# A hybrid mixer and expert layer: repeated bias products ahead of the first gather, separate PSUM banks for the first two expert blocks, norms per tile

## Chip, cores and metric

One core of a Trainium2 chip runs the whole program in one launch. The metric is the time of one execution on the device in microseconds (us). Runs are compared by their median; one execution is profiled, and every row shown comes from it.

## What is computed

576 tokens (a prompt of 512 and 64 sample tokens) of width 1024 go through one layer, all in float32. Cut to what matters:

```
xn   = rmsnorm(x) * g_mix ;  proj = xn @ w_in            # 512 pool columns, 2 x 512 conv columns
h    = x + concat(pool_mix(proj), conv_mix(proj)) @ w_out
hn   = rmsnorm(h) * g_moe ;  logits = hn @ w_router + b_router    # top 4 of 32 experts
for each block of up to 128 rows of one expert e:
    gu  = rows @ w_gate_up[e] + b_gate_up[e]             # 1024 -> 2 x 1024
    hdn = (clip(up, +-7) + 1) * silu'(min(gate, 7))
    y   = hdn @ w_down[e] + b_down[e]                    # 1024 -> 1024
out  = rmsnorm(h + sum over the 4 choices of gate * y)
```

## The kernel before

The engines run programs of their own, written out by hand, with semaphores between them: SP issues the weight loads, POOL (GpSimd) the gathers and scatters, ScalarE (ACT), VectorE (DVE) and TensorE (PE) compute. x lies in five tiles of 128 rows (the fifth has 64).

Opening. SP issues the five tiles of x (L316), six small vectors into `vec_rows` (L318) and then `w_in` in chunks of two transfers (L326). ScalarE squares each tile as it lands (L467, summing along the row) and takes one square root of all five sums at the end (L470). VectorE turns the roots into five diagonal matrices `diag` (L681), and TensorE turns and scales x with them (L1052), eight products of 128 columns per tile; VectorE empties them into `xnT` (L688). Ahead of that, TensorE turns the vectors (L1031) and VectorE copies them (L676): both wait until all six have landed. Then come 16 small turnings of states (L1060 to L1065) and the input projection (L1085).

Experts. After the mixer and the router, each expert is one block, and the rare further blocks of an expert with over 128 rows come behind the 32. A block's rows are gathered by POOL into `row_buf` (L430), turned by TensorE into PSUM (`turn_x`, L1254), and split on ScalarE and VectorE in a rounded part and a remainder (`x_high` L582, `x_low` L948). The weights come in chunks of 1 MB, eight per block for gate and up, four for down, into a ring of eight; ScalarE rounds each (`high`, L534), VectorE takes the remainder (`low_part`, L795), both into buffers of four. TensorE makes three products per weight (L1269): high by high, high by low, low by high. 48 of them make four gate and up chunks, or four down chunks. `sel_cur` times `bias` adds the expert's bias first (L1279 for gate and up, L1298 for down). `swiglu` on VectorE (L960 to L964, with `silu` on ScalarE, L591) makes the hidden values in `up_s`, TensorE turns them (`turn_h`, L1262), and they are split in the same way (L586, L953). PSUM has eight banks: turnings in 0 and 1, down in 2 and 3, gate in 4 and 5, up in 6 and 7.

Blocks 0 and 1 are written out ahead of the loop, which then runs 15 times over two blocks; the last block's down product stands behind it. While block 0 runs, VectorE also computes the slot tables of all later blocks (`slots`, `tables`, `slot_tables`), for which TensorE makes `slot_numbers` (L1243) ahead of its fourth chunk. Ahead of the loop TensorE's order is: bias 0, turn x 0, gate and up 0, turn x 1, bias 1, gate and up 1 (with the turning of block 0's hidden values ahead of its third chunk), turn x 2, down 0, turn hidden 1. Bias 1 waits until block 0's clamps have emptied banks 4 to 7 and until `sel_cur` of block 1 is written, which VectorE does last.

End. After the last down product ScalarE copies the result (`result`, L598), POOL scatters it, SP loads the four choices of every token back (L383), and they are summed and normed.

## Time and profile before

| | us |
|---|---|
| median of 3 runs | 1458.86 (1457.34 to 1459.01) |
| the profiled execution | 1460.4 |
| its span, first to last instruction | 1458.3 |
| TensorE busy | 1386.1 |
| VectorE busy | 1264.3 |
| ScalarE busy | 919.1 |

TensorE is busy for 95% of the span. Busy time does not tell which wait ends last: that is read from the chain of waits, which goes back from the last instruction to what released each step. The granted clock is TensorE's, as a share of full speed: 1.00 is 2.4 GHz and 0.50 is 1.2 GHz.

### The profile page before, as it was taken

The page shows a single profiled execution, that of the slowest core. Times are in us where ns is not written, and L with a number is a line of the kernel's source. Part 1 is how long each engine was busy: PE and PEld are TensorE (multiplying, and loading weights), DVE is VectorE, ACT ScalarE, POOL GpSimd, SP SyncE. Part 2 cuts the span into 40 slices and gives each one's busy share as a digit, 9 for nine tenths or more (in the row PEclk, how much of TensorE's full clock was granted, in tenths as well). Part 3 has the DMA queues.
Part 4 walks back from the last instruction along what each step waited for, and adds up shares of the span by engine and source line. Part 5 has one row for each costly group of instructions (what it writes and reads, how often), then busy time and mean ns, then how long its engine had stood idle before and what let it go on. Part 6 is the DMA issues. An engine that isn't in the chain of part 4 may idle for free.

```text
span 1458.3 us, 18364 instructions
## 1 busy us (share of the span) xinstructions
PE 1386.1 (95%) x6254; PEld 1107.5 (76%) x6254; DVE 1264.3 (87%) x1014; ACT 919.1 (63%) x659; POOL 196.7 (13%) x98
## 2 busy tenths in 40 slices
PE   5999997899999999999999999999999999999964
PEld 5775454688888888888888888888888888888851
DVE  2789858799999999999999999999999999999947
ACT  3002153577777777777777777777777777777732
POOL 1000000101111111111111111111111111111100
PEclk9999997899999999999999999999999999999987
DMA  9303014879999999999998999999999999999818
GB/s 303 112 0 120 6 51 184 348 292 371 370 365 373 368 369 373 366 361 371 374 376 356 376 364 369 359 375 366 365 367 371 365 363 375 366 368 371 333 44 311
DMA packets 100783, 452.73 MB, mean 310 GB/s; under 512 B 13114, under 2 KB 25946, under 8 KB 66763
## 3 DMA queue, kind: packets, MB, share of 16 engines
q1 hardware_dynamic: 89120, 426.39, 74.8%
q0 software_dynamic: 9776, 19.70, 3.6%
q10 hardware_dynamic: 1867, 6.38, 1.2%
q8 instruction: 12, 0.20, 0.1%
q14 instruction: 8, 0.07, 0.0%
HBM read 446.30 MB, written 22.33 MB: 321 GB/s over the span
## 4 chain that ended last, share of the span: by engine, by line
PE 92%; DVE 3%; issue 2%; DMA 2%; ACT 1%; SPq 0%; DVEq 0%; POOLq 0%; ACTq 0%
PE ps L1269 70%; PE ps L1085 6%; PE ps L1112 5%; PE ps L1279 2%; PE ps L1254 2%; PE ps L1262 2%; PE ps L1298 1%; PE ps L1052 1%; DMA h<-in_x_sample_dram 1%; DVE w_lo L795 1%; DMA ring<-choice_rows_dram 1%; PE ps L1141 1%; DVE h L1015 1%; PE ps L1184 0%; PE ps L1340 0%
## 5 line engine op out<-in xcount | busy, mean ns | idle before, releaser
L795 DVE TENSOR_TENSOR w_lo<-ring,w_hi 128x2048 fp32r<-128x2048 f32 x192 | 435.5, 2289 | 41.5 <-ACT w_hi L534 40.1
L795 DVE TENSOR_TENSOR w_lo<-ring_more,w_hi 128x2048 fp32r<-128x2048 f32 x192 | 435.1, 2289 | 40.4 <-ACT w_hi L534 39.0
L534 ACT ACTIVATE w_hi<-ring_more 128x2048 fp32r<-128x2048 f32 x192 | 364.4, 1915 | 111.0 <-PE ps L1269 111.0
L534 ACT ACTIVATE w_hi<-ring 128x2048 fp32r<-128x2048 f32 x192 | 364.9, 1916 | 106.4 <-PE ps L1269 106.3
L1269 PE MATMUL ps<-w_hi,x_hi 128*128 128x512 f32 x1024 | 276.0, 392 | 2.9 <-DVE x_lo L948 2.4
L1269 PE MATMUL ps<-w_hi,x_lo 128*128 128x512 f32 x1024 | 274.6, 390 | 0.0
L1269 PE MATMUL ps<-w_lo,x_hi 128*128 128x512 f32 x1024 | 274.6, 390 | 0.0
L1269 PEld LDWEIGHTS ps<-w_hi,x_hi 128*128 128x128 f32 x1024 | 193.2, 189 | 44.2 <-DVE x_lo L948 2.8
L1269 PEld LDWEIGHTS ps<-w_lo,x_hi 128*128 128x128 f32 x1024 | 192.8, 188 | 40.3
L1269 PEld LDWEIGHTS ps<-w_hi,x_lo 128*128 128x128 f32 x1024 | 192.8, 188 | 40.2
L440 POOL DMA_INDIRECT choice_rows_dram<-y_sb,row_cur x32 | 90.0, 2814 | 939.0 <-issue 873.0
L1269 PE MATMUL ps<-w_hi,h_hi 128*128 128x512 f32 x512 | 158.4, 391 | 0.0
L1269 PE MATMUL ps<-w_lo,h_hi 128*128 128x512 f32 x512 | 158.3, 390 | 0.0
L1269 PE MATMUL ps<-w_hi,h_lo 128*128 128x512 f32 x512 | 158.0, 390 | 0.0
L1269 PEld LDWEIGHTS ps<-w_lo,h_hi 128*128 128x128 f32 x512 | 96.4, 188 | 20.5
L1269 PEld LDWEIGHTS ps<-w_hi,h_hi 128*128 128x128 f32 x512 | 96.4, 188 | 20.4
L1269 PEld LDWEIGHTS ps<-w_hi,h_lo 128*128 128x128 f32 x512 | 96.4, 188 | 20.3
L430 POOL DMA_INDIRECT row_bufs<-normed_rows_dram,idx_cur x34 | 97.4, 2866 | 92.9 <-DVE idx_cur L866 44.9
L1085 PE MATMUL ps<-mixT,ring 128*128 128x288 f32 x384 | 93.5, 406 | 1.5 <-issue 1.5
L1085 PEld LDWEIGHTS ps<-mixT,ring 128*128 128x128 f32 x384 | 72.8, 190 | 21.8 <-issue 1.9
L591 ACT ACTIVATE gate_s<-gate_s 128x1024 f32<-128x1024 f32 x32 | 33.9, 1060 | 80.1 <-DVE gate_s L960 80.1
L1112 PE MATMUL ps<-wout,mixT 128*128 128x512 f32 (+1 forms) x160 | 72.2, 606 | 3.5 <-issue 1.8
(227 smaller groups left out, 990.4 us busy)
## 6 DMA issues: line engine op xcount, KB each, us to landing
ring<-in_w_gate_up_dram SPq DMA_DIRECT2D x128, 1024.0 KB, 7.9
ring_more<-in_w_gate_up_dram SPq DMA_DIRECT2D x128, 1024.0 KB, 7.9
ring<-in_w_down_dram SPq DMA_DIRECT2D x64, 1024.0 KB, 6.6
ring_more<-in_w_down_dram SPq DMA_DIRECT2D x64, 1024.0 KB, 6.2
ring<-in_w_in_dram SPq DMA_DIRECT2D x12, 512.0 KB, 6.8
wout<-in_w_out_dram SPq DMA_DIRECT2D x1, 4096.0 KB, 15.8
ring<-choice_rows_dram SPq DMA_DIRECT2D x4, 1024.0 KB, 13.0
ring_more<-choice_rows_dram SPq DMA_DIRECT2D x4, 1024.0 KB, 15.8
```

The costliest lines, as they stand in the source:

```text
L430: g.indirect_dma_start(row_buf[b][:, :], None, normed_dram[:, :], bass.IndirectOffsetOnAxis(ap=idx_cur[b][:, 0:1], axis=0), bounds_check=T ...
L440: g.indirect_dma_start(rows_dram[:, :], bass.IndirectOffsetOnAxis(ap=row_cur[b][:, 0:1], axis=0), y_sb[b][:, :], None, bounds_check=TOP_K ...
L534: act.activation(out=w_hi[:, c0 % PARTS, :], in_=raw(c0), func=ACT.Copy).then_inc(s_hi, 1)
L591: act.activation(out=gate_s[:], in_=gate_s[:], func=ACT.Silu, scale=ALPHA).then_inc(s_act, 1)
L795: dve.tensor_tensor(w_lo[:, c0 % PARTS, :], raw(c0), w_hi[:, c0 % PARTS, :].bitcast(F32), ALU.subtract).then_inc(s_lo, 1)
L1015: dve.scalar_tensor_tensor(out=h[0:r, j, :], in0=choices(n)[:, k * D:(k + 1) * D], scalar=gates[0:r, j, k:k + 1], in1=h[0:r, j, :], op0=AL ...
L1085: last = pe.matmul(ps[:, b + 2 * a + n, 0:HT], lhsT=w[:, k, :], rhs=xnT[:, k, n * HT:(n + 1) * HT], start=k == 0, stop=k == K - 1)
L1112: last = pe.matmul(ps[0:r, b + n, :], lhsT=yT[:, k, j * P:j * P + r], rhs=wout[:, k, n * 512:(n + 1) * 512], start=k == k0, stop=k == k0 + ...
L1254: last = pe.transpose(ps[:, k // HALF, k % HALF * P:(k % HALF + 1) * P], row_buf[b][:, k * P:(k + 1) * P], ident[:])
L1262: last = pe.transpose(ps[:, k // HALF, k % HALF * P:(k % HALF + 1) * P], up_s[:, k * P:(k + 1) * P], ident[:])
L1269: last = pe.matmul(banks[:, n, :], lhsT=lhs, rhs=w[:, n * 512:(n + 1) * 512], start=False, stop=stop and lhs is lo)
L1279: pe.matmul(ps[:, 4 + n, :], lhsT=sel_cur[i0 % 2][:], rhs=bias[:, n * 512:(n + 1) * 512], start=True, stop=False)
```

## The change

- Opening: the six vectors are issued from ScalarE's queue in place of SP's. ScalarE first takes a square root whose result isn't used, then a square and a root for each tile as it lands. VectorE makes the diagonal of tile j+1 ahead of emptying tile j.
- Entry: once `sel_cur` of block 0 is there, TensorE makes block 0's four bias products three times over (12 products, overwritten afterwards), then turns x of block 0, then makes the bias products. Block 0's split x goes into `h_hi` and `h_lo`, so that block 1's x is turned ahead of block 0's fifth chunk, and split into `x_hi` and `x_lo`, while block 0 still runs. Block 1's gate and up use banks 0 to 3. The hidden values of block 0 are turned into banks 4 and 5, x of block 2 into 6 and 7. VectorE's order changes with it: selection, three chunks of block 1 and only then the clamps of block 0. For block 1 it clamps up (banks 2 and 3) before gate, ahead of down's last chunk, and down 0 waits for that clamp.
- In the loop the bias products also wait for x's remainder.
- End: the last down product uses banks 4 and 5, its bias waits only for the hidden values, and the split of the hidden values is made in two halves, ahead of VectorE's third down chunk.

The diff, cut to its core:

```diff
-            for v, r, a in ((g_mix, 0, 8), (g_moe, 8, 8), (pool_scale, 16, 4), (conv_b, 20, 4), (conv_ln_g, 24, 4), (conv_ln_b, 28, 4)):
-                sp.dma_start(vec_rows[r:r + a, :], v[0].rearrange("(k p) -> k p", p=P)).then_inc(s_vec, 16)
...
+            for v, r, a in ((g_mix, 0, 8), (g_moe, 8, 8), (pool_scale, 16, 4), (conv_b, 20, 4), (conv_ln_g, 24, 4), (conv_ln_b, 28, 4)):
+                act.dma_start(vec_rows[r:r + a, :], v[0].rearrange("(k p) -> k p", p=P)).then_inc(s_vec, 16)
             act.wait_ge(s_pad, 8)
+            act.activation(out=ss[:, 1, :], in_=ss[:, 0, :], func=ACT.Sqrt).then_inc(s_ss, 1)
+            act.wait_ge(s_ss, 1)
             for j in range(J):
+                r = rows[j]
                 act.wait_ge(s_x[j], 16)
-                act.activation(out=junk[j % 2][0:rows[j], :], in_=h[0:rows[j], j, :], func=ACT.Square,
-                               accum_out=ss[0:rows[j], 0, j:j + 1]).then_inc(s_ss, 1)
-                act.wait_ge(s_ss, j + 1)
-            act.activation(out=ss[:, 1, :], in_=ss[:, 0, :], func=ACT.Sqrt, scale=1.0 / D, bias=eps[:]).then_inc(s_ss, 1)
+                act.activation(out=junk[j % 2][0:r, :], in_=h[0:r, j, :], func=ACT.Square,
+                               accum_out=ss[0:r, 0, j:j + 1]).then_inc(s_ss, 1)
+                act.wait_ge(s_ss, 2 * j + 2)
+                act.activation(out=ss[0:r, 1, j:j + 1], in_=ss[0:r, 0, j:j + 1], func=ACT.Sqrt, scale=1.0 / D,
+                               bias=eps[0:r, :]).then_inc(s_ss, 1)
...
-            x_high(0, 0)
-            step(0, 0)
+            x_high(0, 0, dst=h_hi)
+            for c in range(PARTS, GU_CHUNKS):
+                high(c, 0)
+            x_high(1, 0)
+            for c in range(GU_CHUNKS, GU_CHUNKS + AHEAD):
+                high(c, 0)
+            silu(0, 0)
             act.wait_ge(s_tab, 1)
-            step(1, 0)
+            for k in range(AHEAD, GU_CHUNKS):
+                high(gu_chunk(1) + k, 0)
+                if k == GU_CHUNKS // 2 - 1:
+                    h_high(0, 0, src=psh0)
+            for m in range(DN_CHUNKS):
+                high(dn_chunk(0) + m, 0)
+            x_high(2, 0, src=psx2)
+            silu(1, 0)
...
+            act.wait_ge(s_thd, 2 * nit + 2)
+            for half in range(2):
+                ks = slice(HALF * half, HALF * half + HALF)
+                act.activation(out=h_hi[:, ks, :].rearrange("p k t -> p (k t)"), in_=ps[:, half, :], func=ACT.Copy,
+                               scale=1.0 / ALPHA).then_inc(s_end_hi, 1)
             result(0, nit)
-            h_high(1, nit)
...
-            dve.wait_ge(s_ss, J + 1)
-            link(dve.reciprocal(ss[:, 2, :], ss[:, 1, :]))
-            for j in range(J):
+
+            def scale_of(j):
+                dve.wait_ge(s_ss, 2 * j + 3)
+                link(dve.reciprocal(ss[:, 2, j:j + 1], ss[:, 1, j:j + 1]))
                 dve.tensor_scalar(diag[:, j, :], ident[:], ss[:, 2, j:j + 1], None, ALU.mult).then_inc(s_xr, 1)
+            scale_of(0)
             for j in range(J):
                 r = rows[j]
+                if j + 1 < J:
+                    scale_of(j + 1)
...
-            x_low(0, 0)
+            x_low(0, 0, dst=h_lo, hi=h_hi)
             slots()
             tables()
             slot_tables()
-            step(0, 0)
-            step(1, 0)
+            tokens(2, 0)
+            for c in range(PARTS, GU_CHUNKS):
+                low_part(c, 0)
+            x_low(1, 0)
+            select(1, 0)
+            for c in range(GU_CHUNKS, GU_CHUNKS + AHEAD):
+                low_part(c, 0)
+            swiglu(0, 0)
+            places(0, 0)
+            tokens(3, 0)
+            for k in range(AHEAD, GU_CHUNKS):
+                low_part(gu_chunk(1) + k, 0)
+                if k == GU_CHUNKS // 2 - 1:
+                    h_low(0, 0, src=psh0)
+            for m in range(DN_CHUNKS - 1):
+                low_part(dn_chunk(0) + m, 0)
+            dve.wait_ge(s_used, gu_chunk(1) + GU_CHUNKS)
+            clamp_up(src=psd)
+            clamp_gate(src=pst)
+            low_part(dn_chunk(0) + DN_CHUNKS - 1, 0)
+            hidden(1, 0)
+            x_low(2, 0, src=psx2)
+            select(2, 0)
+            places(1, 0)
...
-            for m in range(DN_CHUNKS - 1):
+            for m in range(2):
                 low_part(dn_chunk(1, last=True) + m, nit)
-            h_low(1, nit)
-            low_part(dn_chunk(1, last=True) + DN_CHUNKS - 1, nit)
+            for half in range(2):
+                ks = slice(HALF * half, HALF * half + HALF)
+                dve.wait_ge(s_end_hi, half + 1)
+                dve.scalar_tensor_tensor(out=h_lo[:, ks, :].rearrange("p k t -> p (k t)"), in0=ps[:, half, :], scalar=1.0 / ALPHA,
+                                         in1=h_hi[:, ks, :].bitcast(F32).rearrange("p k t -> p (k t)"),
+                                         op0=ALU.mult, op1=ALU.subtract).then_inc(s_end_lo, 1)
+            for m in range(2, DN_CHUNKS):
+                low_part(dn_chunk(1, last=True) + m, nit)
...
+            def gate_up_bias(i0, it, bank=4):
                 i = i0 + 2 * it
                 pe.wait_ge(s_sel, i + 1)
                 if i0:
+                    pe.wait_ge(s_x_lo, i + 1)
+                if i0 > 1:
                     pe.wait_ge(s_free, i)
                 for n in range(4):
-                    pe.matmul(ps[:, 4 + n, :], lhsT=sel_cur[i0 % 2][:], rhs=bias[:, n * 512:(n + 1) * 512], start=True, stop=False)
-
-            def gate_up(i0, it, between=None, at=2):
+                    pe.matmul(ps[:, bank + n, :], lhsT=sel_cur[i0 % 2][:], rhs=bias[:, n * 512:(n + 1) * 512], start=True, stop=False)
...
+                bank = 4 if last_block else 2
+                if last_block:
+                    pe.wait_ge(s_hdn, i + 1)
+                else:
+                    pe.wait_ge(s_h_lo, i + 1)
+                if i0 == 0:
+                    pe.wait_ge(s_free, 2)
+                elif not last_block:
                     pe.wait_ge(s_y, i)
                 for n in range(2):
...
+                    if last_block and k % HALF == 0:
+                        pe.wait_ge(s_end_lo, k // HALF + 1)
...
+            pe.wait_ge(s_sel, 1)
+            for n in range(12):
+                pe.matmul(ps[:, 4 + n % 4, :], lhsT=sel_cur[0][:], rhs=bias[:, n % 4 * 512:(n % 4 + 1) * 512], start=True, stop=True)
+            turn_x(0, 0)
             gate_up_bias(0, 0)
-            turn_x(0, 0)
-            gate_up(0, 0, between=slot_numbers, at=3)
-            turn_x(1, 0)
-            gate_up_bias(1, 0)
-            gate_up(1, 0, between=lambda: turn_h(0, 0))
-            turn_x(2, 0)
+            gate_up(0, 0, between={3: slot_numbers, 4: lambda: turn_x(1, 0)}, hi=h_hi, lo=h_lo)
+            gate_up_bias(1, 0, bank=0)
+            gate_up(1, 0, between={2: lambda: turn_h(0, 0, bank=4)}, bank=0)
+            turn_x(2, 0, bank=6)
             down(0, 0)
             turn_h(1, 0)
```

## Rows read from the trace of the kernel before

**Rows 1.** the page, the chain that ended last, its shares by engine

```profile
PE 92%; DVE 3%; issue 2%; DMA 2%; ACT 1%; SPq 0%; DVEq 0%; POOLq 0%; ACTq 0%
```

**Rows 2.** the chain in order of time, opening: start us, us, what

```profile
2.66 9.94 DMA h<-in_x_sample_dram
12.68 1.15 ACT xT L467 x2
...
16.12 11.68 PE ps L1052 x80
30.32 62.09 PE ps L1085 x256
```

**Rows 3.** the timeline, opening: start us, us, engine, line, operation [idle before <-releaser]

```profile
5.18 0.30 SPq L318 DMA_DIRECT2D vec_rows<-in_conv_ln_b_dram  x1
...
12.23 0.28 PE L1031 MATMUL ps<-ident,vec_rows 32*128 32x32 f32 x1 [12.23 <-DMA vec_rows<-in_conv_ln_b_dram]
...
15.14 0.30 ACT L470 ACTIVATE ss<-ss,eps 128x5 f32<-128x5 f32 x1
```

**Rows 4.** one transfer, conv_w (62 KB) on POOL's queue, issued at 3.57 us

```profile
DMA to landing us min/median/max: 7.1/7.1/7.1
```

**Rows 5.** one transfer, the third of w_in, issued at 7.0 us

```profile
DMA to landing us min/median/max: 12.8/12.8/12.8
```

**Rows 6.** groups by line, ScalarE's table loads (count, busy, mean ns, idle before)

```profile
L555 ACT ACT_TABLE_LOAD x1 | 1.3, 1283 | 0.0
```

**Rows 7.** the chain in order of time, entry and one later block

```profile
250.69 11.20 PE ps L1269 x36
...
310.91 10.91 PE ps L1269 x48
...
323.61 21.76 PE ps L1269 x96
```

**Rows 8.** the timeline, entry to the experts

```profile
242.42 2.04 PE L1279 MATMUL ps<-bias,sel_cur 128*128 128x512 f32 x4
...
246.34 1.97 PE L1254 MATMUL ps<-ident,row_bufs 128*128 128x128 f32 x8 [1.88 <-DMA row_bufs<-normed_rows_dram,idx_cur]
...
263.67 8.89 DVE L795 TENSOR_TENSOR w_lo<-ring_more,w_hi 128x2048 fp32r<-128x2048 f32 x4
...
284.18 2.07 PE L1279 MATMUL ps<-bias,sel_cur 128*128 128x512 f32 x4 [6.08 <-DVE sel_cur L944]
```

**Rows 9.** stretches of 1 us: us, PE, PEld, DVE, ACT, POOL busy, PEclk, DMA share, GB/s

```profile
256.00:257.00 1.00, 1.00 (x5) 0.83 (x4) 0.97 (x3) 0.73 (x1) 0.00 (x0) 0.71 1.09 459
...
280.00:281.00 1.00, 0.00 (x0) 0.00 (x0) 1.00 (x2) 0.99 (x2) 0.00 (x0) 0.73 1.03 422
...
287.00:288.00 1.00, 1.00 (x5) 0.80 (x4) 0.00 (x0) 0.00 (x0) 0.31 (x1) 0.85 0.82 86
...
1400.00:1401.00 1.00, 0.58 (x1) 0.50 (x2) 1.00 (x2) 0.00 (x0) 0.03 (x1) 0.52 0.27 99
```

**Rows 10.** the timeline, end of the last block

```profile
1395.45 1.03 PE L1262 MATMUL ps<-ident,up_s 128*128 128x128 f32 x8
...
1399.06 1.22 DVE L953 SCALAR_TENSOR_TENSOR h_lo<-ps,h_hi 128x1024 fp32r<-128x1024 f32 x1
...
1400.41 0.79 PE L1298 MATMUL ps<-bias,sel_cur 128*128 128x512 f32 x1 [3.93 <-DVE h_lo L953]
...
1413.50 1.02 ACT L598 ACTIVATE y_sb<-ps 128x1024 f32<-128x1024 f32 x1 [14.11 <-PE ps L1269]
```

**Rows 11.** the timeline, block 1's end and the loop's first bias

```profile
313.83 1.22 DVE L960 TENSOR_SCALAR gate_s<-ps 128x1024 f32<-128x1024 f32 x1
...
317.39 1.22 DVE L948 TENSOR_TENSOR x_lo<-ps,x_hi 128x1024 fp32r<-128x1024 f32 x1
...
318.52 0.22 DVE L944 CAST sel_cur<-selm 128x128 fp32r<-128x128 f32 x1
...
322.45 1.16 PE L1279 MATMUL ps<-bias,sel_cur 128*128 128x512 f32 x4
```

More of the change, by code:

```diff
@@ L107, in hybrid_moe_step @@
         pst = ps[:, 0:2, :].rearrange("p b n -> p (b n)")
+        psh0, psx2 = psg, psu
         with ExitStack() as mix:
@@ L300, in n_loops @@
             return eng.value_load(nit_i[0:1, 1:2], min_val=E // 2 - 1, max_val=(E + MAX_OVER) // 2 - 1)
-        def chunks_of(i0):
-            return range(PARTS, GU_CHUNKS + AHEAD) if i0 == 0 else range(AHEAD if i0 == 1 else 0, GU_CHUNKS)
         def raw(c0):
@@ L597, in result @@
                 act.wait_ge(s_used, dn_end(i0, last) + PER_LOOP * it)
-                act.activation(out=y_sb[i0 % 2][:], in_=psd, func=ACT.Copy).then_inc(s_y, 1)
+                act.activation(out=y_sb[i0 % 2][:], in_=psg if last else psd, func=ACT.Copy).then_inc(s_y, 1)
             def step(i0, it):
-                for k in chunks_of(i0):
+                for k in range(GU_CHUNKS):
                     high(gu_chunk(i0) + k, it)
                     if k == GU_CHUNKS // 2 - 1:
-                        if i0 >= 2:
-                            result(i0 - 2, it)
-                        if i0 >= 1:
-                            h_high(i0 - 1, it)
-                if i0 >= 1:
-                    for m in range(DN_CHUNKS):
-                        high(dn_chunk(i0 - 1) + m, it)
+                        result(i0 - 2, it)
+                        h_high(i0 - 1, it)
+                for m in range(DN_CHUNKS):
+                    high(dn_chunk(i0 - 1) + m, it)
                 x_high(i0 + 1, it)
                 silu(i0, it)
-            x_high(0, 0)
-            step(0, 0)
-            act.wait_ge(s_tab, 1)
-            step(1, 0)
+            x_high(0, 0, dst=h_hi)
[5 more added lines that the diff above has]
+            silu(0, 0)
+            act.wait_ge(s_tab, 1)
+            for k in range(AHEAD, GU_CHUNKS):
+                high(gu_chunk(1) + k, 0)
+                if k == GU_CHUNKS // 2 - 1:
+                    h_high(0, 0, src=psh0)
+            for m in range(DN_CHUNKS):
+                high(dn_chunk(0) + m, 0)
+            x_high(2, 0, src=psx2)
+            silu(1, 0)
             nit = n_loops(act)
@@ L964, in swiglu @@
                 dve.scalar_tensor_tensor(out=up_s[:], in0=up_s[:], scalar=1.0, in1=gate_s[:], op0=ALU.add, op1=ALU.mult).then_inc(s_hdn, 1)
+            def swiglu(i0, it):
+                dve.wait_ge(s_used, gu_chunk(i0) + GU_CHUNKS + PER_LOOP * it)
+                clamp_gate()
+                clamp_up()
+                hidden(i0, it)
             def step(i0, it):
                 tokens(i0 + 2, it)
-                for k in chunks_of(i0):
+                for k in range(GU_CHUNKS):
                     low_part(gu_chunk(i0) + k, it)
-                    if k == GU_CHUNKS // 2 - 1 and i0 >= 1:
+                    if k == GU_CHUNKS // 2 - 1:
                         h_low(i0 - 1, it)
-                if i0 >= 1:
-                    for m in range(DN_CHUNKS):
-                        low_part(dn_chunk(i0 - 1) + m, it)
+                for m in range(DN_CHUNKS):
+                    low_part(dn_chunk(i0 - 1) + m, it)
                 swiglu(i0, it)
@@ L1284, in gate_up @@
                 for k in range(K):
-                    if between is not None and k == at:
-                        between()
+                    if k in between:
+                        between[k]()
                     c = gu_chunk(i0) + k
                     pe.wait_ge(s_lo, c + 1 + PER_LOOP * it)
-                    last = product(ps[:, 4:8, :], x_hi[:, k, :], x_lo[:, k, :], w_hi[:, c % PARTS, :], w_lo[:, c % PARTS, :], k == K - 1)
+                    last = product(ps[:, bank:bank + 4, :], hi[:, k, :], lo[:, k, :], w_hi[:, c % PARTS, :], w_lo[:, c % PARTS, :], k == K - 1)
                     last.then_inc(s_used, 1)
@@ L1305, in down @@
                     part_of = slice(k % 2 * D, (k % 2 + 1) * D)
-                    last = product(ps[:, 2:4, :], h_hi[:, k, :], h_lo[:, k, :], w_hi[:, c % PARTS, part_of], w_lo[:, c % PARTS, part_of], k == KF - 1)
+                    last = product(ps[:, bank:bank + 2, :], h_hi[:, k, :], h_lo[:, k, :], w_hi[:, c % PARTS, part_of], w_lo[:, c % PARTS, part_of], k == KF - 1)
                     if k % 2:
```

41 lines of the change are left out of this document (21 added, 20 removed).

## The prediction

> **What bounds the kernel now.** I read the chain of waits first: nine tenths of it is TensorE [rows 1], so a change pays where TensorE waits, or runs slowly, on that chain. Three places are left to look for, and the chain in order of time gives them.
>
> The opening. The fifth tile of x is the last to land, at 2.66 + 9.94 = 12.6 us; ScalarE squares it, and only then takes one square root over all five tiles; the first scaled turning of x starts at 16.12 and the projection at 30.3 [rows 2]. Up to 16.12 TensorE does one small turning, of the vectors, at 12.23, when the last of them has landed [rows 3].
>
> The entry to the experts. TensorE waits for the first gather, turns x from 246.34, then waits for the split. Its first three chunks take 11.20 us from 250.69; eight chunks take 21.76 later, 2.72 each, so three are worth 8.16 [rows 7, 8]. The granted clock says why: it is raised in the stretch from 256, falls again in that from 280, when TensorE has stood since 278.1 (284.18 - 6.08), and is back in that from 287 [rows 8, 9]. Between the two blocks TensorE sits 6.08 us until block 1's selection is written [rows 8].
>
> The end. The last turning of the hidden values is at 1395.45; the remainder is subtracted only at 1399.06, behind three weight chunks on VectorE, and the last down product starts at 1400.41, clock at half, and its result is copied at 1413.50 [rows 9, 10].
>
> **The opening, part by part.** Between 16.12 and 30.32 TensorE does 14.2 us of work that the change keeps [rows 2]. So the projection comes earlier by as much as TensorE starts earlier, until another input is later. On ScalarE: six DMA issues moved from SP, at 0.30 us each there [rows 3], done by about 2.9 if ScalarE begins with SP, whose fifth issue is at 2.66 [rows 2] (an estimate); a table load of 1.28 [rows 6]; the added square root of 0.30; then square 1.15 [rows 2] and root 0.30 of tile 0, and the 0.68 that lie between the root's end and TensorE's start (15.44 to 16.12) [rows 2, 3]. That is 6.6, with handovers 6.9. The issues lie ahead of the table load on ScalarE, and the x tiles behind it; SP's weight loads are issued some 2 us earlier, into engines that are busy anyway.
>
> But VectorE needs the turned vectors first: the turning takes 0.28 [rows 3], the copy some 0.2, and then come the same 0.7, so TensorE starts about 1.2 after the last vector's landing. Before, it landed at 12.2, queued behind x. On a queue of its own no row shows it. The nearest is 62 KB of conv_w on POOL's queue, which took 7.1 us against the same x traffic [rows 4]: from an issue at 2.9 it would land at 10.0, TensorE would start at 11.2 and the gain be 4.9. At the other end ScalarE's 6.9 bounds it: 9.2. No better than before is 2.7 (12.2 + 1.2 against 16.12). I take a landing at 6.9, a start at 8.1 and a gain of **8.0**: the vectors are 4 KB and less and are issued while x is still being issued, where conv_w came behind all of it.
>
> The Trainium skill (DMA: Bandwidth & Descriptors, Queues, rings and completion order) says that each DMA engine goes round its queues a packet at a time; by that rule the vectors would overtake most of x, the landing would not bind, and the sum would have 9.2. The conv_w row does not look like it, so the value lies between.
>
> Nothing else is late by then: the fifth tile lands at 12.6, is ready at 14.8 and needs a fifth of 11.68; TensorE comes to it later, at about 17.5. The first weight chunk is two transfers; the third landed at 7.0 + 12.8 = 19.8 [rows 5], so the second was some 2 us earlier (an estimate), and TensorE wants it at 8.1 + 14.2 = 22.3. Per tile VectorE now waits for tile j+1's root before it empties tile j; that root is ready first in each case (tile 4 at 14.6, tile 3's products after 16). Behind the projection the chain is TensorE's or follows it, so the 8.0 stays.
>
> **The entry to the experts.** The 12 repeats start where the bias products start now, at 242.42 [rows 8]. Cold, four of these took 1.9 us from start to start, so 12 take 5.5 and end at 247.9; the rows give 3.1 us (284.18 to about 287.3) to 5.9 us (250.69 to about 256.6) of work before the clock rises [rows 7 to 9]. With a rise 3.1 us in they end at 246.7, with one 4.5 us in at 247.3. The gather lands at 246.3, so the repeats delay the turning by 0.3 to 1.6; but that turning, 1.97 cold, is 1.03 at full clock [rows 8, 10]. Block 0's first product then comes at 250.0 to 252.1; I take 251.0, 0.3 later than now, with block 0's bias products inside the wait for the split, at full clock.
>
> Three chunks at 2.72: 259.2. Slot numbers and tables took 1.8 from there to VectorE's fifth chunk (261.9 to 263.67): that now starts at 261.0, **2.7** early. From here VectorE sets the pace, by its own list: four chunks 8.9 (269.9); block 1's x remainder and selection 1.22 and 0.22 (271.3); three chunks 6.7 (278.0); clamps and hidden values 3.6 (281.6); one chunk, h's remainder and two small copies 3.5 (285.1); seven chunks 15.6 (300.7); clamp of block 1's up half 1.2 (301.9), with handovers 302.3, a chunk at 2.22 [rows 8, 11]. TensorE, beside it: block 0's other chunks from 263.5 to 274.4, bias 0.9, eight chunks 21.8, two turnings and about 1 us of waiting for the hidden values: 300. It then waits some 2.4 us for that clamp, since down uses the banks of block 1's up half: this is what is late next, in place of the 6.08. Down takes 11.5 from its bias: 313.8, against 310.91 + 10.91 = 321.8 now [rows 7]. That is 8.0; less 0.3 for a tail of handovers, **7.7**. Without the warm start it is 4, with the clamp's wait gone it would be 10.
>
> In the loop the bias products now wait for x's remainder too. That is written by 318.6 and the bias starts at 322.45 [rows 11], so it costs nothing while those 3.9 us hold.
>
> **The end.** The last down product gets its own banks, so its bias runs right behind the turning (end 1396.4), and h is split in halves, ahead of the third chunk on VectorE. A half costs about half of 1.22 on either engine: high half at 1397.0, remainder at 1397.7. Four chunks at full clock take 10.9 [rows 7]: 1408.6 against 1413.5. The pause is 1 us where it was 4, so the clock stays. ScalarE's copy of the other block's result stands behind the two halves, 1.1 us late, and the last weight chunk with it: ready at 1398.3 + 2 x 2.22 = 1402.8 or little later, where TensorE wants it at 1397.7 + 3 x 2.72 = 1405.9. **4.7**, with 3.5 if the clock falls all the same.
>
> **Sum.** 8.0 + 7.7 + 4.7 = 20.4 us. The profiled execution took 1460.4 (span 1458.3); the median of three is 1458.86, 0.1% below. From the profiled run 1440.0, from the median 1438.5.
>
> **Rivals.** First, the vectors land late, because x fills the DMA engines ahead of them: 4.9 or 2.7 in place of 8.0, 1441.6 to 1443.8. For it speaks the conv_w row, against it the size. Chance 0.22.
>
> Second, the repeats don't do what they are for: the clock is still at half at block 0's first chunk, as it is now, with a bias and a turning of 2 us each ahead of it. The turning is then 1.6 us later and cold, the chunks lose 3 again, and 7.7 becomes about 3.7: 1442.5. Against it: 12 repeats, the turning and the bias are over 8 us nearly without a pause, more than any rise in the rows needed. Chance 0.13.
>
> Third, alternating square and root on ScalarE reloads tables. Two loads of 1.28 more per tile would make each tile 4.1 us; the fifth would be ready near 26, and the opening would gain nothing: 1446.5. The same pair runs per tile from L552 and L555, and there one load stands for five tiles [rows 6], so 0.02. The Trainium skill (ScalarE: Activation LUTs, Table sets: the hidden batching unit) asks to finish one set's functions before another's; it also says that cheap functions are in every set, and the row agrees for square.
>
> Fourth, slower: the added wait in the loop binds. Should x's remainder come more than 3.9 us later in a block, TensorE stands, 30 times. It decides at 3.9 + 20.4/30 = 4.6 us; at 5 us later it costs 33 and gives 1471. VectorE's list in the loop is not changed, so 0.02.
>
> **How the numbers follow.** The forecast has 0.61. Its own ends: 9.2 + 9.3 + 5.2 = 23.7 gained (1435) and 6 + 6.5 + 4 = 16.5 (1442). Reaching to the first two rivals and the third's edge, the range is 1434 to 1446. A measurement of this kernel can tell about 0.2%, 2.9 us, from no change. Under 2.9 of gain needs the opening and the entry both to fail, or a bit of the fourth: 0.03; the fourth and the unseen on that side 0.03; faster 0.94.
>
> **What the profile would show.** Right: TensorE's first scaled turning near 8 and the projection near 22; one table load before the first square; granted clock at full at block 0's first chunk; no 6 us stall between the blocks but one of 2 to 3 before block 0's down bias; the last down product ending about 12 us after the last turning. The vectors' landing row settles the first rival, the clock in the 14 us after the first repeat the second, the waits in front of the loop's bias the fourth. The sum is wrong if the projection's start turns out bound by its weights, or VectorE's list has a wait that I did not see.

## The result, and the profile after

The changed kernel takes 1440.15 us (median of 4 runs, 1439.46 to 1442.63) against 1458.93 for the kernel before beside it: a ratio of 0.9875, 95% interval 0.9858 to 0.9892. Predicted were 1438.5, between 1434 and 1446. Its profiled execution took 1442.63, with a span of 1440.7 against 1458.3: 17.6 us less, where the sum had 20.4.

The page of the changed kernel, the chain that ended last, its shares by engine:

```profile
PE 91%; DVE 4%; DMA 2%; issue 1%; ACT 1%; ACTq 0%; SPq 0%; DVEq 0%; POOLq 0%
```

Beside [rows 1] about one hundredth of the span has moved from TensorE to VectorE: in the entry to the experts the chain now runs through VectorE's weight chunks, as the prediction's list had it. TensorE's busy time is the same (1386.0 us, 1386.1 before).

The chain of the changed kernel in order of time (start us, us, what), opening. It answers to [rows 2]:

```profile
2.79 5.44 DMA vec_rows<-in_conv_ln_b_dram
...
9.45 11.92 PE ps L1107 x80
...
23.90 62.09 PE ps L1140 x256
```

The chain now begins with the issues of the six vectors on ScalarE's queue; the last of them, issued at 2.79, landed at 8.23. TensorE starts at 9.45 (16.12 before), the projection at 23.90 (30.32): 6.4 us.

The same chain, entry to the experts, for [rows 7]:

```profile
234.11 5.46 PE ps L1380 x12
...
243.17 8.46 PE ps L1324 x36
...
253.50 8.81 DVE w_lo L814 x4
...
277.79 15.50 DVE w_lo L814 x7
293.29 1.15 DVE up_s L980
...
295.57 12.22 PE ps L1324 x48
```

Block 0's first three chunks take 8.46 us, not 11.20. From the fifth chunk (253.50) VectorE sets the pace, but for one step over TensorE and ScalarE (273.79 to 277.76), up to its clamp of block 1's up half.

The timeline of the changed kernel at two places of the entry (start us, us, engine, line, operation, in brackets the idle time before and what ended it), for [rows 8]:

```profile
239.36 1.44 PE L1309 MATMUL ps<-ident,row_bufs 128*128 128x128 f32 x8
...
294.57 1.00 PE L1361 MATMUL ps<-bias,sel_cur 128*128 128x512 f32 x2 [2.39 <-DVE up_s L980]
```

The 6.08 us stall in front of block 1's bias is gone; in its place are 2.39 us in front of block 0's down bias. Stretches of 1 us of the same kernel (columns as in [rows 9]; the granted clock is the first number behind the POOL column) show what that wait cost on top of itself:

```profile
239.00:240.00 1.00, 1.00 (x6) 0.80 (x5) 0.00 (x0) 0.00 (x0) 0.64 (x1) 0.50 0.60 205
240.00:241.00 1.00, 1.00 (x8) 0.96 (x8) 0.00 (x0) 0.16 (x1) 0.00 (x0) 0.91 1.00 418
294.00:295.00 1.00, 0.43 (x2) 0.35 (x3) 1.00 (x2) 0.23 (x1) 0.00 (x0) 0.90 1.01 426
295.00:296.00 1.00, 1.00 (x4) 0.81 (x3) 1.00 (x2) 0.41 (x1) 0.00 (x0) 0.50 1.05 442
...
298.00:299.00 1.00, 1.00 (x6) 0.83 (x5) 1.00 (x2) 0.00 (x0) 0.00 (x0) 0.90 0.99 418
```

The clock rises only at about 240.2, behind 12 repeats, and falls to half at about 294.8, behind the wait, until 298.2: down 0 takes 12.22 us where the same 48 products take 10.91 [rows 7].

The timeline of the changed kernel, end, for [rows 10]:

```profile
1381.43 1.03 PE L1317 MATMUL ps<-ident,up_s 128*128 128x128 f32 x8
1382.22 0.70 PE L1361 MATMUL ps<-bias,sel_cur 128*128 128x512 f32 x2
...
1383.95 0.73 PE L1324 MATMUL ps<-w_hi,h_hi 128*128 128x512 f32 x2 [1.03 <-DVE h_lo L1045]
...
1395.16 1.02 ACT L600 ACTIVATE y_sb<-ps 128x1024 f32<-128x1024 f32 x1 [8.85 <-PE ps L1324]
```

The pause is 1.03 us where it was 3.93, and from the last turning to the copy of the result it is 13.7 us where it was 18.05.

Cut at the same instructions, the 17.6 us lie here. The column "again" is a second profiled execution of the same kernel (below).

| stretch | before | after | gain | again, gain | predicted |
|---|---|---|---|---|---|
| start to the projection | 30.32 | 23.90 | 6.4 | 7.1 | 8.0 |
| projection to the last router product (`over_before`) | 211.89 | 210.00 | 1.9 | 0.6 | none |
| from there to block 1's turning of hidden values | 79.45 | 73.73 | 5.7 | 8.1 | 7.7 |
| from there to the last turning (the loop) | 1073.79 | 1073.80 | 0.0 | 0.0 | 0 |
| last turning to the copy of the result | 18.05 | 13.73 | 4.3 | 4.3 | 4.7 |
| copy to the end | 44.80 | 45.54 | -0.7 | -0.5 | 0 |
| sum | 1458.3 | 1440.7 | 17.6 | 19.7 | 20.4 |

### The profile page after: what moved, and what is told of

The parts are those of the page before. It is cut to its first block, busy times and chain, and to the rows that moved or that the text cites. A ratio compares the mean times of both kernels' runs of the same rounds, so it can differ in the third digit from the quotient of the medians.

```text
span 1440.7 us, 18408 instructions
## 1 busy us (share of the span) xinstructions
PE 1386.0 (96%) x6266; PEld 1109.5 (77%) x6266; DVE 1265.5 (88%) x1019; ACT 919.2 (64%) x664; POOL 193.1 (13%) x98
## 4 chain that ended last, share of the span: by engine, by line
PE 91%; DVE 4%; DMA 2%; issue 1%; ACT 1%; ACTq 0%; SPq 0%; DVEq 0%; POOLq 0%
PE ps L1324 70%; PE ps L1140 6%; PE ps L1167 5%; DVE w_lo L814 2%; PE ps L1317 2%; PE ps L1336 2%; PE ps L1309 2%; DMA ring<-choice_rows_dram 2%; PE ps L1361 1%; PE ps L1107 1%; PE ps L1239 1%; DVE h L1070 1%; PE ps L1196 1%; PE ps L1380 0%; DMA vec_rows<-in_conv_ln_b_dram 0%
## 5 line engine op out<-in xcount | busy, mean ns | idle before, releaser
L1324 PE MATMUL ps<-w_hi,x_hi 128*128 128x512 f32 x992 | 265.5, 390 | 0.0
L1324 PE MATMUL ps<-w_hi,x_lo 128*128 128x512 f32 x992 | 265.4, 390 | 0.0
L1324 PE MATMUL ps<-w_lo,x_hi 128*128 128x512 f32 x992 | 265.3, 390 | 0.0
L1324 PEld LDWEIGHTS ps<-w_lo,x_hi 128*128 128x128 f32 x992 | 186.4, 188 | 38.5
L1324 PEld LDWEIGHTS ps<-w_hi,x_lo 128*128 128x128 f32 x992 | 186.4, 188 | 38.5
L1324 PEld LDWEIGHTS ps<-w_hi,x_hi 128*128 128x128 f32 x992 | 186.2, 188 | 38.6 <-DVE w_lo L814 0.2
L1324 PE MATMUL ps<-w_hi,h_hi 128*128 128x512 f32 x544 | 167.8, 392 | 2.5 <-DVE h_lo L967 1.5
L1324 PE MATMUL ps<-w_lo,h_hi 128*128 128x512 f32 x544 | 167.1, 391 | 0.0
L1324 PE MATMUL ps<-w_hi,h_lo 128*128 128x512 f32 x544 | 167.0, 391 | 0.0
L1324 PEld LDWEIGHTS ps<-w_hi,h_hi 128*128 128x128 f32 x544 | 102.5, 189 | 24.7 <-DVE h_lo L967 1.9
```

What stands on the lines that cost most here:

```text
L1324: last = pe.matmul(banks[:, n, :], lhsT=lhs, rhs=w[:, n * 512:(n + 1) * 512], start=False, stop=stop and lhs is lo)
```

## The experiments

Twelve runs. The table has for each the ratio to the kernel before on the same chip, and from its profiled execution the landing of the last vector, the start of the projection, and the entry (third line of the table above). In vec_later and best no engine stands waiting for the vectors, and their landing is left out.

| run | ratio (95%) | landed | projection | entry |
|---|---|---|---|---|
| before | 1 | 12.2 | 30.32 | 79.45 |
| after | 0.9875 (0.9858 to 0.9892) | 8.2 | 23.90 | 73.73 |
| after_again | 0.9871 (0.9855 to 0.9887) | 7.9 | 23.22 | 71.31 |
| open_only | 0.9951 (0.9938 to 0.9964) | 10.6 | 25.41 | 79.37 |
| end_only | 0.9971 (0.9961 to 0.998) | 15.6 | 30.16 | 79.00 |
| vec_on_sp | 0.9915 (0.9902 to 0.9928) | 13.4 | 28.22 | 72.99 |
| vec_later | 0.9869 (0.9854 to 0.9885) | | 22.52 | 71.38 |
| no_repeats | 0.9873 (0.9859 to 0.9887) | 7.6 | 22.51 | 71.19 |
| bias_first | 0.9869 (0.9854 to 0.9884) | 7.4 | 22.49 | 75.57 |
| swap_only | 0.9983 (0.9974 to 0.9992) | 15.3 | 30.97 | 76.39 |
| repeats_old_order | 0.9997 (0.9987 to 1.0007) | 12.2 | 28.38 | 78.49 |
| clamp_early | 0.9847 (0.9834 to 0.9861) | 7.7 | 23.42 | 70.25 |
| clamp_no_repeats | 0.9864 (0.9847 to 0.9881) | 9.6 | 24.88 | 69.38 |
| best | 0.9854 (0.9839 to 0.9869) | | 22.56 | 69.40 |

### The opening: alone, with the vectors back on SP, and with their turning later

**open_only**, the kernel before with the opening of the change:

```diff
-                sp.dma_start(vec_rows[r:r + a, :], v[0].rearrange("(k p) -> k p", p=P)).then_inc(s_vec, 16)
...
+                act.dma_start(vec_rows[r:r + a, :], v[0].rearrange("(k p) -> k p", p=P)).then_inc(s_vec, 16)
...
+                act.activation(out=ss[0:r, 1, j:j + 1], in_=ss[0:r, 0, j:j + 1], func=ACT.Sqrt, scale=1.0 / D,
+                               bias=eps[0:r, :]).then_inc(s_ss, 1)
...
+                if j + 1 < J:
+                    scale_of(j + 1)
```

Expected:

> The kernel before with the opening part alone. In the changed kernel's trace the projection starts at 23.9 in place of 30.3 (6.4 us), and between there and the first bias products another 1.9 us went, where the kernel before had the clock at half from 133 to 137. Theory: the opening is worth 6.4, and the 1.9 is where a fall of the clock happens to come, not the change's; so 6.4 us faster, give or take 2 in one execution. Rival: the earlier start moves the work behind it too and the whole 8.3 belongs to it.

Measured: 1451.81 us, 7.4 us off 1459.2. Its chain in order of time, opening:

```profile
2.79 7.80 DMA vec_rows<-in_conv_ln_b_dram
...
11.81 11.07 PE ps L1059 x80
```

The same issue at 2.79 lands at 10.6 here. TensorE follows a landing by 1.2 us in each profile of this opening that waits for it, as predicted; what varies is the landing. Between projection and router this profile gains 0.6 us (211.25 against 211.89), so the rival's whole 8.3 doesn't belong to the opening.

**vec_on_sp**, the changed kernel with the vectors on SP behind x again:

```diff
-                act.dma_start(vec_rows[r:r + a, :], v[0].rearrange("(k p) -> k p", p=P)).then_inc(s_vec, 16)
...
+                sp.dma_start(vec_rows[r:r + a, :], v[0].rearrange("(k p) -> k p", p=P)).then_inc(s_vec, 16)
```

Expected:

> The changed kernel with the six vectors issued on SP behind x again. Theory: TensorE's start hangs on the last vector's landing (8.34 in the changed kernel), which goes back to 12.2: start at 13.3 in place of 9.45, 3.9 us slower than the changed kernel (1444.0). Rival: the norms per tile alone give the start, and the queue matters little: within 1 us of the changed kernel.

Measured: 1445.99 us, 5.8 above the changed kernel, 4.0 in the profiled spans (1444.7 and 1440.7), where 3.9 were expected. The chain:

```profile
5.74 7.68 DMA vec_rows<-in_conv_ln_b_dram
...
14.63 11.06 PE ps L1107 x80
```

The square and root per tile are still there, yet the projection begins at 28.22: of the opening's gain, 4.3 (28.22 to 23.90) hang on the queue in this pair of profiles and 2.1 (30.32 to 28.22) are left for the rest. The vectors bind in both. That the 2.1 belong to the square and root per tile is not shown: with the old opening, repeats_old_order too has its projection at 28.38.

**vec_later**, the changed kernel with the turning of the vectors behind the first two tiles of x on TensorE, and their copy behind two diagonals on VectorE (the diff shows TensorE's part):

```diff
-            pe.wait_ge(s_vec, 16 * 6)
-            pe.transpose(ps[:, 6, 0:32], vec_rows[:], ident[0:32, 0:32]).then_inc(s_tsmall, 1)
...
+                if j == 1:
+                    pe.wait_ge(s_vec, 16 * 6)
+                    pe.transpose(ps[:, 6, 0:32], vec_rows[:], ident[0:32, 0:32]).then_inc(s_tsmall, 1)
```

Expected:

> The changed kernel with the turning of the vectors behind the first two tiles of x on TensorE, and their copy behind two diagonals on VectorE. Theory: TensorE's start hangs on the vectors' landing (7.7 to 10.6 us in the traces); freed of it, it starts 0.7 after the first tile's root, at about 6.9, and the projection is 2 to 4.9 us earlier. With a landing near 8 the vectors are turned behind tile 1 without a wait: 2.5 us faster than the changed kernel (1437.6). Rival: TensorE then waits for later tiles (the fifth is ready at 15) or for the first weight chunk (18 or later): less than 1 us.

Measured: 1440.50 us, ratio 0.9869, nothing gained; the 2.5 us were a miss. TensorE's timeline:

```profile
6.81 5.24 PE L1106 MATMUL ps<-row_bufs,h 128*128 128x128 f32 x32 [6.81 <-DVE row_bufs L694]
11.99 0.24 PE L1111 MATMUL ps<-ident,vec_rows 32*128 32x32 f32 x1
14.23 1.94 PE L1106 MATMUL ps<-row_bufs,h 128*128 128x128 f32 x15 [2.00 <-DVE row_bufs L694]
```

TensorE does start at 6.81 (the prediction's bound from ScalarE was 6.9), but stands 2.00 us after the vectors: VectorE makes tile 2's diagonal only when it has copied the vectors and emptied tile 0. The projection comes at 22.52, no earlier than with a landing at 7.6 in no_repeats (22.51). Whether another order on VectorE would let the earlier start count, no run shows.

### The repeats and the order of turning and bias

**no_repeats**, the changed kernel without the 12 repeated products:

```diff
-            for n in range(12):
-                pe.matmul(ps[:, 4 + n % 4, :], lhsT=sel_cur[0][:], rhs=bias[:, n % 4 * 512:(n % 4 + 1) * 512], start=True, stop=True)
```

Expected:

> The changed kernel without the 12 repeats (their results are overwritten, so nothing of the computation is missing). Theory: the repeats buy the full clock at block 0's first chunk; without them the turning starts when the gather lands, 0.8 us earlier, but the first three chunks take some 11 us again in place of 8.46: about 1.7 us slower than the changed kernel (1441.9). Rival: the new order, in which the bias products follow the turning while x is split, is enough to raise the clock: the same or up to 0.8 faster than the changed kernel.

Measured: 1439.52 us, ratio 0.9873: the same as with them. My theory (the repeats buy the clock) fell, and the rival held. TensorE's timeline:

```profile
237.82 1.94 PE L1309 MATMUL ps<-ident,row_bufs 128*128 128x128 f32 x8 [3.84 <-DMA row_bufs<-normed_rows_dram,idx_cur]
239.41 2.05 PE L1336 MATMUL ps<-bias,sel_cur 128*128 128x512 f32 x4
242.13 1.20 PE L1324 MATMUL ps<-w_hi,h_hi 128*128 128x512 f32 x4 [0.67 <-DVE h_lo L967]
```

The turning and the bias are at half clock (1.94 and 2.05 us), one right behind the other, and with the first chunk the clock is up: the three chunks take 8.45 us, against 11.20 [rows 7]. From the last router product to block 0's first chunk it is 8.35 us, with the repeats 9.27 and, in after_again, 8.48.

**bias_first**, no_repeats with bias and turning in the order of the kernel before:

```diff
-            turn_x(0, 0)
             gate_up_bias(0, 0)
+            turn_x(0, 0)
```

Expected:

> The changed kernel without the repeats and with block 0's bias products ahead of the turning of x, as before the change. Without the repeats alone the kernel kept its time, and the first three chunks took 8.45 us. Theory now: what raises the clock is that turning and bias follow one another without a pause while x is split; with the bias ahead, TensorE pauses for the gather and for the split, the clock is at half at the first chunk, three chunks take 10 to 11.3 us, and the kernel is 1.5 to 2.8 us slower than without repeats (1441 to 1442.3). Rival: the chunks' clock owes nothing to this order (separate banks, earlier inputs): 1439.5 and 8.5 us.

Measured: 1441.36 us, within the 1441 to 1442.3 expected. Its chain:

```profile
242.11 11.35 PE ps L1324 x36
...
255.32 8.80 DVE w_lo L814 x4
...
296.39 1.19 PE ps L1361 x2
297.58 11.89 PE ps L1324 x48
```

The three chunks take 11.35 again and the entry is 75.6, 4.4 longer than in no_repeats: 2.9 for the chunks, and about 1.5 for a clock that fell in front of down 0 (1.19 for its bias and 11.89 for its products, against 0.70 and 10.91). The order decides the 2.9 in the profiles; the 1.5 is the clock in the later wait, taken up below. In the medians the loss does not show: 0.9869 (0.9854 to 0.9884) and 0.9873 (0.9859 to 0.9887) come from different series and differ by less than their intervals.

**swap_only**, the converse: the kernel before with the order turned round, nothing else:

```diff
-            gate_up_bias(0, 0)
             turn_x(0, 0)
+            gate_up_bias(0, 0)
```

Expected:

> The kernel before with one edit: block 0's x is turned first, and its four bias products come behind the turning, in TensorE's wait for the split. No repeats, nothing else of the change. Theory (the order alone raises the clock): the turning starts when the gather lands, the first product about 4.3 us later, the first three chunks take 8.5 us in place of 11.2, VectorE's fifth chunk and all behind it come 2.7 us earlier: ratio 0.998 of the kernel before, about -2.7 us. Rival (the clock rises there only because of other parts of the change, such as block 1's order or the earlier opening): three chunks take 11.2 again and the time is within 1 us of before.

Measured: 1457.13 us, ratio 0.9983 (0.9974 to 0.9992): 2.5 us by the ratio, 2.1 between the medians. Its chain:

```profile
251.13 8.45 PE ps L1269 x36
```

Three chunks in 8.45, and the entry 3.1 us shorter. So this gain needs neither the repeats nor block 1's new order. All fourteen profiles agree: where the bias stands ahead of the turning and there are no repeats (before, open_only, end_only, bias_first), the three chunks take 10.00 to 11.35 us; in the ten others they take 8.44 to 8.50.

**repeats_old_order**, the kernel before with the repeats and nothing else:

```diff
+            pe.wait_ge(s_sel, 1)
+            for n in range(12):
+                pe.matmul(ps[:, 4 + n % 4, :], lhsT=sel_cur[0][:], rhs=bias[:, n % 4 * 512:(n % 4 + 1) * 512], start=True, stop=True)
             gate_up_bias(0, 0)
             turn_x(0, 0)
```

Expected:

> The kernel before with one edit: 12 repeats of block 0's bias products ahead of its bias and of its turning, in the old order. Theory (repeats can raise the clock, but the old order makes them late): 12 repeats take 5.5 us from about 242.4, then bias and turning; the first three chunks take 8.2 to 8.5 us, but begin some 2.5 to 3.5 us later relative to the start of the repeats than in the kernel before, so that the time is within 1 us of before. Rival (repeats don't raise the clock at all): three chunks take 11.2 us and begin later as well, 3 to 4 us slower than before.

Measured: ratio 0.9997 (0.9987 to 1.0007). Its chain:

```profile
240.49 4.88 PE ps L1315 x12
245.37 0.93 PE ps L1279 x4
246.30 0.89 PE ps L1254 x8
...
249.55 8.50 PE ps L1269 x36
...
280.33 2.07 PE ps L1279 x4
282.40 7.00 PE ps L1269 x24
```

Repeats do raise the clock: bias and turning run at full speed, and the chunks take 8.50. But the repeats hold the turning back: the first chunk comes 9.27 us after the last router product against 8.48. Of the 1.9 us that are left (2.7 less 0.8), another 1.0 goes at block 1's first 24 products, 7.00 us where before took 6.02: behind the same 6.08 us stall the clock rises 5.2 us after block 1's bias starts, in before 3.1. So the entry is 1.0 us shorter where the swap gives 3.1; the repeats answer for 0.8 of that difference, the later rise for most of the rest. The rival (no rise at all) is out, and the theory's 2.5 to 3.5 us of delay was too much.

### The wait in front of block 0's down product

**clamp_early**, the changed kernel with block 1's clamps ahead of VectorE's third down chunk in place of its fourth:

```diff
-            for m in range(DN_CHUNKS - 1):
+            for m in range(DN_CHUNKS - 2):
                 low_part(dn_chunk(0) + m, 0)
...
-            low_part(dn_chunk(0) + DN_CHUNKS - 1, 0)
+            for m in range(DN_CHUNKS - 2, DN_CHUNKS):
+                low_part(dn_chunk(0) + m, 0)
```

Expected:

> The changed kernel with VectorE's clamps of block 1 ahead of the third down chunk in place of behind it. Theory: the 2.39 us wait in front of the first down bias is VectorE's third chunk and clamp; with the clamp a chunk earlier it starts when the products end, and the wait is about 1.2: 1.2 us faster, and up to 2.9 where the clock fell in that wait. Rival: the third chunk, now later, is what down waits for instead: nothing gained.

Its chain:

```profile
290.88 1.24 DVE up_s L980
...
292.25 0.70 PE ps L1362 x2
292.96 10.89 PE ps L1325 x48
```

Measured: 1438.11 us, ratio 0.9847 (0.9834 to 0.9861). Down 0 waits 0.54 us (about 1.2 were expected), its clock stays up, and the entry is 70.25. The rival is out: down 0 doesn't wait for its third chunk, as its products take 10.89. On the same chip all five runs (1437.80 to 1438.37) lie below all four of vec_later (1439.62 to 1442.74), which has the wait of 2.4 us and the same entry otherwise.

**clamp_no_repeats** is that kernel without the repeats:

```diff
-            for n in range(12):
-                pe.matmul(ps[:, 4 + n % 4, :], lhsT=sel_cur[0][:], rhs=bias[:, n % 4 * 512:(n % 4 + 1) * 512], start=True, stop=True)
```

Expected:

> The changed kernel without the 12 repeats and with block 1's two clamps ahead of VectorE's third down chunk. Theory (the repeats do nothing for the time here, the earlier clamp removes the 2.4 us wait of block 0's down): ratio about 0.985 to the kernel before, 1.5 to 3.5 us below the changed kernel run beside it. Rival (the two share their gain: the repeats were what let the earlier clamp count): no faster than the changed kernel beside it.

Measured: 1439.62 us, ratio 0.9864 (0.9847 to 0.9881), 0.9 below after_again beside it, less than the 1.5 expected and within the intervals. Its entry is 69.38, 1.9 shorter than after_again's, but in its profile the vectors landed at 9.6, and the projection came 1.7 later.

**best** has no repeats, the earlier clamps and the later turning of the vectors:

```diff
-            for n in range(12):
-                pe.matmul(ps[:, 4 + n % 4, :], lhsT=sel_cur[0][:], rhs=bias[:, n % 4 * 512:(n % 4 + 1) * 512], start=True, stop=True)
...
-            for m in range(DN_CHUNKS - 1):
+            for m in range(DN_CHUNKS - 2):
...
+                if j == 1:
+                    pe.wait_ge(s_vec, 16 * 6)
```

Expected:

> The changed kernel without repeats, with the clamps a chunk earlier and the vectors behind two tiles. Theory: the three add up: 0 + 1.2 + 2.5 = 3.7 us faster than the changed kernel, 1436.4. Rival: the gains overlap or the opening has another floor: 1438 or above.

Measured: 1438.29 us, ratio 0.9854 (0.9839 to 0.9869), at the rival's 1438 and not at 1436.4: the 2.5 of vec_later isn't there. Entry 69.40, projection at 22.56. The three kernels with the earlier clamps have entries of 69.4 to 70.3 where the others without a fall of the clock have 71.2 to 71.4. That they beat the changed kernel as a whole is likely and not shown: the intervals overlap.

### The end alone, and the changed kernel once more

**end_only**, the kernel before with the change's end:

```diff
-            for m in range(DN_CHUNKS - 1):
+            for m in range(2):
                 low_part(dn_chunk(1, last=True) + m, nit)
-            h_low(1, nit)
-            low_part(dn_chunk(1, last=True) + DN_CHUNKS - 1, nit)
+            for half in range(2):
...
+            for m in range(2, DN_CHUNKS):
+                low_part(dn_chunk(1, last=True) + m, nit)
```

Expected:

> The kernel before with the end part alone. Theory: the last product ends 4.3 us earlier after the last turning (13.7 us in place of 18.05), and the tail behind it keeps its length: 4.3 us faster. Rival: the tail behind it is 0.7 us longer, as in the changed kernel's profile, because the choices are read back no sooner: 3.6.

Measured: 1454.47 us, ratio 0.9971, 4.7 us in the medians; the timeline at the end:

```profile
1393.16 1.03 PE L1273 MATMUL ps<-ident,up_s 128*128 128x128 f32 x8
...
1406.92 1.02 ACT L599 ACTIVATE y_sb<-ps 128x1024 f32<-128x1024 f32 x1 [8.88 <-PE ps L1280]
```

13.76 us from the turning to the copy, as in the changed kernel. The end stands by itself. The rival is out: from the copy on it takes 44.1 us, not more than the 44.8 before.

**after_again** is the changed kernel, unedited.

Expected:

> The changed kernel once more, on the same chip as the three others, as their measure: ratio 0.987 to the kernel before. Where the vectors land varies between executions: a landing near 7.7 us instead of 8.3 would give a projection that starts near 22.5 to 23.3 instead of 23.9. The wait ahead of block 0's down bias should be there again (2.4 us); whether the clock falls in it is open, a fall costs about 1 to 1.5 us of down 0 (12.2 instead of 10.9).

Its chain and, last, its timeline's down bias:

```profile
234.69 5.03 PE ps L1380 x12
...
242.96 8.46 PE ps L1324 x36
...
295.06 10.89 PE ps L1324 x48
```

```profile
294.35 0.71 PE L1361 MATMUL ps<-bias,sel_cur 128*128 128x512 f32 x2 [2.39 <-DVE up_s L980]
```

The wait is 2.39 us to the hundredth, and this time the clock does not fall in it: down 0 takes 10.89. With the gain of the opening at 7.1, the span falls by 19.7.

## Why the prediction came close, and where its steps missed

**The opening** (8.0 predicted, 6.4 and 7.1 measured). The mechanism was right: the landing of the vectors binds, TensorE follows 1.2 us later, one table load stands ahead of the first square, and neither `w_in` nor the fifth tile is late. The term that was mis-sized is "I take a landing at 6.9": it was 8.23, which is 1.3 of the 1.6 us missing; the other 0.25 is TensorE's work up to the projection, 14.45 us and not 14.2. Seven profiles with the vectors on ScalarE's queue have it at 7.4, 7.6, 7.7, 7.9, 8.2, 9.6 and 10.6. That is between the bounds taken (10.0 by `conv_w`, and no wait at all), and once beyond the later one. What the gain is counted from varies as well: with the old opening the projection began at 28.38, 30.16, 30.32 and 30.97, and in end_only and swap_only it was the vectors (landed at 15.6 and 15.3), not the fifth tile, that TensorE's start hung on. So the first rival's mechanism did occur: at half its size in the changed kernel's own profile (6.4, between 8.0 and 4.9), and in open_only, where the projection came 4.9 earlier, in full. The Trainium skill (DMA: Bandwidth & Descriptors, Queues, rings and completion order) has each DMA engine go round its queues packet by packet. The rows agree as far as a queue of its own helps (7.4 to 10.6 against 12.2 to 15.6 on SP); they don't agree with the reading that small transfers then pass x unhindered, for a vector of 2 KB still took 4.6 to 7.8 us from its issue.

**A gain that the sum did not have.** 1.9 us lie between the projection and the router. About 0.6 is the change's: all kernels with the vectors on ScalarE's queue have 1.15 to 1.16 us, all others 1.80 to 1.81, in front of TensorE's output products. ScalarE's two stores of states stand ahead of that; with the vectors gone before, the first takes 0.35 us to issue, else 0.65. That gives 0.30; the other 0.3 was not traced. The remaining 1.3 is where the clock fell. In before's profile the first 48 output products take 22.53 us, in end_only's, with the same mixer, 20.84: that is 1.7. The changed kernel's profile loses some 0.4 of it again at its last 16 router products (1.82 us, all but the start at half clock, where after_again's take 1.12). after_again loses 1.7 as well, further on, with 15.67 for 32 such products that take 13.97 in after.

**The entry** (7.7 predicted, 5.7 and 8.1 measured). Most of the working held. From block 0's first product to block 0's down bias the list gave 51.3 us (251.0 to 302.3); it took 51.40 in after and 51.39 in after_again. The wait of some 2.4 was 2.39. "With the clamp's wait gone it would be 10": clamp_early gained 9.2, clamp_no_repeats and best, without the repeats, 10.1. Three steps failed.

First, the role of the repeats. The prediction let the warm start hang on them ("Without the warm start it is 4"). Without the warm start it is 3.9 indeed (bias_first), but that the number agrees is luck, as 1.5 of the loss there is the clock in front of down 0; and it is the order that brings the warm start: no_repeats gains 8.3 and swap_only 3.1. I had read block 0's cold chunks as a lack of work ahead of them. What the rows show is that before, 2.04 us of bias and 1.97 of turning had pauses of 1.88 and 2.37 us behind them [rows 8]; the second one stands in the timeline of the kernel before:

```profile
250.69 2.07 PE L1269 MATMUL ps<-w_hi,x_hi 128*128 128x512 f32 x4 [2.37 <-DVE x_lo L948]
```

With the turning first, the two stand together, 3.6 us without a pause, and the clock rises at their end. That the order does it is shown by swap_only and bias_first; that it does so through these pauses is how I read the rows. The Trainium skill (TensorE: Matmul & The Clock Gate, Loop structure matters more than you think) has the loop nest decide whether products stay warm, and sets products back to back against a loop that waits between them. The rows agree within some 4 us of work: 11.20 us for three chunks with the two pauses, 8.45 without (swap_only).

Second, the repeats' own cost. They were to end at 247.3, 4.9 us after their start, and delay block 0's first product by 0.3. In after they ran 5.25 us to the start of the turning, which was then half cold (1.44), and the product came 0.8 late: 0.5 of the missing 2.0. In after_again it was not late at all, since the clock rose earlier in the repeats. On the whole they are worth nothing: 71.31 with them, 71.19 without.

Third, the clock in the new wait. The prediction put a price on the wait's length and none on the clock behind it. In after it fell: bias 1.00 in place of 0.71, down 12.22 in place of 10.89, 1.6 us. That and the 0.5 make up the 2.0 that were missing. Six profiles have the wait of 2.4: the clock fell in after, bias_first and vec_on_sp, and held in after_again, no_repeats and vec_later.

The remainder of the entry belongs to block 1's own banks and earlier x. bias_first has it without the repeats and the swap: 3.9 us, or 5.4 without the 1.5 that the clock took in front of down 0. With swap_only's 3.1 that makes 8.5, where no_repeats gained 8.3. How it divides between the banks, the earlier x and VectorE's order, no run shows.

**The end** (4.7 predicted, 4.3 measured). The mechanism was right. The first product came 2.5 us after the turning in place of 2.25, and the four chunks with the copy's wait took 11.2, not 10.9. Behind the copy 0.7 and 0.5 were lost, which was not in the sum; over the fourteen profiles, with the same program there, that stretch takes 43.7 to 45.7 us, so the loss isn't shown to be the change's.

**The rivals.** The second (clock at half at block 0's first chunk) did not occur; its price of 3.7 lies near bias_first's 3.9 by luck. It counted a delay of 1.6 us, and bias_first has none (its first chunk comes 8.37 us after the last router product, before 8.48), but lost 1.5 to the clock in front of down 0. The third is out: one load of tables, 1.28 us. The fourth is out: the loop takes 1073.8 in both. The total came so close to the forecast (1.7 us) partly by luck: in this pair of profiles the unforeseen 1.9, of which 1.3 is where the clock happened to fall, made up for part of what the opening and the entry lacked. after_again, in which the clock held through the wait, is at 19.7 of 20.4.

## What to carry to other kernels

Before adding work that keeps TensorE's clock up, look at the order of the short work that is there: bias products moved from ahead of a wait into the next one, behind the turning, gave all that 12 repeats gave, with two lines exchanged. A small input that gates the first stage belongs on a queue that has nothing ahead of it, but allow for a landing that varies by some 3 us under load, and don't put the forecast at its early end. When a stall is replaced by a shorter one on TensorE, price the clock behind it as well, with a fall and without.

## What the hardware did that was not expected

- The same wait (2.37 to 2.40 us) in front of the same product let the clock fall in three profiles and not in three others; a fall cost 1.4 to 1.6 us. In the changed kernel's repeats the clock rose once 6.1 us after the first of them and once, in after_again, 4.4 us after.
- Six vectors of 2 to 4 KB, on a queue of their own and issued by 2.8 to 3.1 us, landed anywhere between 7.4 and 10.6.
- The first transfer issued on ScalarE's queue took 0.60 to 0.65 us to issue, the following vectors 0.29 to 0.41, and a store of states 0.65 as the first and 0.35 behind the vectors. Being first is not the whole of it: on SP's queue before, the first tile of x took 0.39 us to issue, and the first vector, sixth in that queue, 0.53.
